# Two pairs of tiles streamed together, with the column sums on TensorE

## What was changed

- The retention keys and values of pairs 0 and 1 (eight sums, one per PSUM bank, the norm's and the states' banks included) are summed in the stream; the gate leaves the stream and becomes an ordinary job. The order is pair 0 chunk 0, the norm of pair 1, then chunk c of pair 0 before chunk c - 1 of pair 1.
- Pair 0's x is kept in `x0`, pair 1's rounded tokens in `h1`, both in the place of weights that come later; pieces 6 and 7 of the weights are split after the stream.
- For pairs 0 and 1 the squares are summed over k by TensorE too (24 one-column matmuls, in two halves), not by VectorE. The spread root is copied out of PSUM and applied by chunks.
- VectorE starts the modulation sums without waiting for the norm; five semaphores of this stage are used again by the next stage.
- Pair 1 has the stream's jobs taken out of its turn; the readers of keys and values of both pairs are moved into pair 0's turn, and the second stage's w_ada quarters are spread in another way.

```diff
-    STREAMED = JOBS[0:5]
+    FIRST_PAIRS = 2
+    STREAMED = JOBS[1:5]
+    STREAM = [(p, job) for p in range(FIRST_PAIRS) for job in STREAMED]
+    ORDER = STREAM + [(p, job) for p in range(PAIRS) for job in jobs_of(p)]
+    STREAM_BANKS = [6, 4, 3, 1, 0, 2, 7, 5]
+    QUARTERS_AT = [0] * POINTS + [1] * POINTS + [2, 3, 3, 3, 3, 3, 3, 2] * (PAIRS - 3)
+    H0_AT, H1_AT = (1, 2, 4, 6), (3, 5, 7, 8)
...
 (tensor)
             def sum_squares(g):
-                pe.wait_ge(halves, g + 1)
-                pe.wait_ge(xn_ready, g)
+                if g < FIRST_PAIRS:
+                    if g:
+                        pe.wait_ge(root_copied, g)
+                    for k in range(KT):
+                        if k % (KT // 2) == 0:
+                            pe.wait_ge(squared, 2 * g + k // (KT // 2) + 1)
+                        for c, (start, _) in enumerate(columns_of(PW)):
+                            last = pe.matmul(norm_col[:, c:c + 1], sq[:, k % (KT // 2), start:start + P], keep["ones"][:, 0:1],
+                                             start=(k == 0 and c == 0), stop=(k == KT - 1), skip_group_check=True)
+                        if k == KT // 2 - 1:
+                            last.then_inc(ssum_ready, 1)
+                    last.then_inc(ssum_ready, 1)
+                    return
...
+            def stream_chunk(p, c):
+                pe.wait_ge(w_lo, c + 1)
+                if p == 0:
+                    pe.wait_ge(h_lo, c + 1)
+                else:
+                    pe.wait_ge(h1_lo, c + 1)
+                    pe.wait_ge(root_copied, 2)
+                for k in range(c * CK, (c + 1) * CK):
+                    for job in STREAMED:
...
             sum_squares(0)
             spread_norms(0)
-            pe.wait_ge(wg_lo, 1)
+            stream_chunk(0, 0)
+            sum_squares(1)
+            spread_norms(1)
+            for c in range(1, CHUNKS):
+                stream_chunk(0, c)
+                stream_chunk(1, c - 1)
+            stream_chunk(1, CHUNKS - 1)
+            retention_state(0)
+            pe.wait_ge(wg_lo, 1)
...
 (vector)
-            sum_tiles(0)
-            sum_modulation(0)
-            average(0)
-            sum_modulation(1)
-            normalise(0)
             for c in range(CHUNKS):
+                sum_modulation(2 * c)
+                if c == 0:
+                    average(0)
+                sum_modulation(2 * c + 1)
+                finish_modulation(c)
+                if c == 0:
+                    copy_root(0)
+                normalise_chunk(0, c)
+                split_weights(c)
+                split_chunk(0, c)
+                if c == 1:
+                    average(1)
+                    copy_root(1)
                 if c:
-                    sum_modulation(2 * c)
+                    normalise_chunk(1, c - 1)
+                    split_second(c - 1)
...
-            sum_half(1, 0)
+            normalise_chunk(1, CHUNKS - 1)
+            split_second(CHUNKS - 1)
...
 (scalar)
+            for c in range(CHUNKS):
+                if c == 0:
+                    split_weights(0)
+                modulate_chunk(0, c)
+                round_chunk(0, c)
+                if c == 0:
+                    square(1)
+                else:
+                    split_weights(c)
+                    modulate_chunk(1, c - 1)
+                    round_second(c - 1)
```

More of the change, by code:

```diff
@@ L212, in other_tokens @@
             w_raw = [raw0, raw1]
+        with (nc.sbuf_tensor("oth_w0_place", [P, 2, 2, KT, W], F32R), nc.sbuf_tensor("oth_x0", [P, KT, PW], F32) as x0,
+              nc.sbuf_tensor("oth_x0_rest", [P, 2 * KT * W - KT * PW], F32),
+              nc.sbuf_tensor("oth_h1", [P, 2, KT, 2 * P], F32R) as h1):
+            pass
         w = [m.sb(f"w{i}", [P, 2, 2, KT, W], F32R) for i in range(2)]
@@ L267, in other_tokens @@
         first_loaded, wg_loaded, logit_loaded = m.sem("first_loaded"), m.sem("wg_loaded"), m.sem("logit_loaded")
-        half_loaded = [m.sem(f"half_loaded{i}") for i in range(2)]
+        x1_loaded, rope1_loaded = m.sem("x1_loaded"), m.sem("rope1_loaded")
+        root_copied, scaled_chunk, h1_hi, h1_lo = (m.sem(n) for n in ("root_copied", "scaled_chunk", "h1_hi", "h1_lo"))
         w_loaded = [m.sem(f"w_loaded{i}") for i in range(PIECES)]
@@ L291, in other_tokens, with number, bank_at, rkpre_of @@
         s_loaded, s_stored, s_step = m.sem("s_loaded"), m.sem("s_stored"), m.sem("s_step")
-        def job_number(p, i):
-            return len(JOBS) * p + i
+        def number(p, job):
+            return ORDER.index((p, job))
         def read_of(p, job):
[L298 to L301, removed]
+            if (p, job) in DVE_READS:
+                return dve_read, DVE_READS.index((p, job)) + 1
+            return act_read, ACT_READS.index((p, job)) + 1
+        def bank_at(p, job):
+            i = BANK_OF[(p, job)]
+            if i < BANKS:
+                return acc[:, i, :]
+            return norm_ps[:, :] if i == BANKS else st_ps[:, i - BANKS - 1, :, :].rearrange("p h e -> p (h e)")
+        def rkpre_of(tile):
+            return early_rk[tile] if tile < 2 * FIRST_PAIRS else rkpre
+        def quarters_of(i):
+            return range(sum(QUARTERS_AT[:i]), sum(QUARTERS_AT[:i + 1]))
         def piece_memory(i):
@@ L385, in load_x @@
                     sp.dma_start(x[:, :, :], a["x_own"]).then_inc(x_loaded, 16)
[L387 to L391, removed]
             def load_quarters(i):
-                for q in range(2 * i, min(2 * i + 2, QUARTERS)):
+                for q in quarters_of(i):
                     c, part = divmod(q, D // QUARTER)
@@ L500, in _, with square @@
         def _(act):
-            def square(g, halves_=(0, 1)):
-                at = columns(g)
-                for c in halves_:
+            def square(g):
+                at, src = columns(g), x0 if g == 0 else x
+                for c in range(2):
                     if g == 1:
-                        act.wait_ge(half_loaded[c], 32)
+                        act.wait_ge(x1_loaded, 16)
                     else:
@@ L508, in square @@
                     act.wait_ge(ssum_ready, 2 * g + c)
-                    act.activation(sq[:, :, 0:width(g)], x[:, c * KT // 2:(c + 1) * KT // 2, at], ACT.Square).then_inc(squared, 1)
+                    if g == 2 and c == 0:
+                        act.wait_ge(roped, 2 * FIRST_PAIRS)
+                    act.activation(sq[:, :, 0:width(g)], src[:, c * KT // 2:(c + 1) * KT // 2, at], ACT.Square).then_inc(squared, 1)
             def split_weights(i):
@@ L514, in split_weights, with modulate_chunk @@
                 act.activation(hi, raw_, ACT.Copy).then_inc(w_hi, 1)
[L516 to L523, removed]
+            def modulate_chunk(g, c):
+                src = x0 if g == 0 else x
+                if g < FIRST_PAIRS:
+                    act.wait_ge(scaled_chunk, (H0_AT, H1_AT)[g][c])
+                    act.wait_ge(gain_step, 2 * (c + 1))
+                else:
+                    act.wait_ge(xn_ready, g + 1 - FIRST_PAIRS)
+                for k in range(c * CK, (c + 1) * CK):
+                    last = act.activation(src[:, k, columns(g)], src[:, k, columns(g)], ACT.Identity, scale=keep["gain1"][:, k:k + 1],
@@ L524, in modulate @@
                                           bias=keep["mod"][:, k:k + 1])
-                    if k % CK == CK - 1:
-                        last.then_inc(h_ready, 1)
-                        after(k // CK)
+                last.then_inc(h_ready, 1)
+            def modulate(g):
+                for c in range(CHUNKS):
+                    modulate_chunk(g, c)
             def round_chunk(p, c):
                 k = slice(c * CK, (c + 1) * CK)
-                act.wait_ge(h_ready, CHUNKS * p + c + 1)
@@ L555, in _, with logarithms, decays @@
             square(0)
+            def logarithms():
+                act.wait_ge(logit_loaded, 16)
+                act.activation(lgabs[:, :], logit[:, :], ACT.Abs).then_inc(lg_act, 1)
+                act.wait_ge(lg_act, 1)
+                act.activation(lgabs[:, :], lgabs[:, :], ACT.Exp, scale=-1.0).then_inc(lg_act, 1)
+                act.wait_ge(lg_act, 2)
+                act.activation(lgabs[:, :], lgabs[:, :], ACT.Ln, bias=1.0).then_inc(lg_act, 1)
+            def decays():
+                act.wait_ge(const_loaded, 16 * 5)
+                act.wait_ge(lg_dve, 2)
+                for d in range(2):
+                    for h in range(HEADS):
+                        g = keep["lg"][:, 4 * d + h:4 * d + h + 1]
+                        act.activation(wboth[:, d, h, :], dist[:, d, :], ACT.Exp, scale=g).then_inc(lg_act, 1)
+                        act.activation(cdec[:, 4 * d + h:4 * d + h + 1], count[:, d:d + 1], ACT.Exp, scale=g).then_inc(cdec_ready, 1)
@@ new lines, in _ @@
+            for c in range(CHUNKS):
+                if c == 0:
[8 more added lines that the diff above has]
+                    round_second(c - 1)
+                if c == 2:
```

(141 more changed lines are left out.)

253 lines of the change are left out of this document (134 added, 119 removed).

## The computation

```python
mod = (jax.nn.silu(cond) @ w_ada + b_ada)[:, None, :]
sh1, sc1, g1, sh2, sc2, g2 = jnp.split(mod, 6, axis=-1)
h = rms_norm(x, norm1_g) * (1 + sc1) + sh1
proj = h @ w_in                      # rq rk rv rg | mqk mv mo | mgate
rk = axial_rope(rk * HD_RET ** -0.5)
# scan over chunks of 128 tokens, of which the state is kept:
s_new = s * chunk_decay + einsum('bhsd,bhse->bhde', ki * to_end, vi)
# ... mLSTM keys: silu(centred_conv(mqk)), values mv, gates mgate
# then output projection, residual, squared-ReLU MLP, residual, final norm
```

## Where the time went without the edit

| | |
|---|---|
| median of three runs | 930.71 us |
| the profiled execution | 925.96 us, span of its slowest core (core 5) 923.5 us |
| spans of the eight cores | 908.1 to 923.5 us |
| TensorE busy | 839.9 us, 91% |
| VectorE busy | 578.8 us, 63% |
| ScalarE busy | 372.6 us, 40% |
| DMA | 126.34 MB, 137 GB/s over the span |
| core 5, 0 to 31.6 us | TensorE busy 2.86 us |
| core 5, 31.6 to 117 us | TensorE busy 68.59 of 85.4 us, mean granted clock 0.88 |
| core 5, 117 to 390 us | TensorE busy 273.0 of 273.0 us, granted clock 1.00 |

### Profiler output for the unedited kernel

How to read it: one execution, slowest core, us unless ns; L and a number is a source line. 1 busy time by engine, 2 the same in 40 slices (tenths; PEclk the granted TensorE clock), 3 DMA queues, 4 the chain that set the end, 5 groups by cost and what they waited for, 6 DMA issues and landing times. The chain is left out here.

```text
span 923.5 us, 13412 instructions; the slowest of 8 cores (908.1 to 923.5 us)
## 1 busy us (share of the span) xinstructions
PE 839.9 (91%) x5198; PEld 755.6 (82%) x5198; DVE 578.8 (63%) x1214; ACT 372.6 (40%) x637; POOL 21.0 (2%) x28
## 2 busy tenths in 40 slices
PE   0677799999999999999887989999699999999995
PEld 0557689898988889897576877878599999999995
DVE  4769646564656646478666785675556798734341
ACT  1553632343332433425742343443435655533330
POOL 1000000000000000000000000000000000000000
PEclk9979799999999999999989997999889999999997
DMA  8993322314141232242858622340545666455421
GB/s 229 304 310 110 98 81 75 116 58 133 58 136 49 82 103 79 96 128 88 251 153 215 212 69 69 95 149 16 180 148 171 217 228 206 141 179 155 151 83 52
DMA packets 60702, 126.34 MB, mean 137 GB/s; under 512 B 8216, under 2 KB 33432, under 8 KB 60000
## 3 DMA queue, kind: packets, MB, share of 16 engines
q1 hardware_dynamic: 60416, 125.38, 44.2%
q10 hardware_dynamic: 224, 0.12, 0.0%
HBM read 115.17 MB, written 10.17 MB: 136 GB/s over the span
## 5 line engine op out<-in xcount | busy, mean ns | idle before, releaser
L135 PE MATMUL oth_acc<-oth_w,oth_hT 128*128 128x512 f32 x336 | 135.2, 402 | 3.4 <-DVE oth_w L895 3.4
L136 PE MATMUL oth_acc<-oth_w,oth_hT 128*128 128x512 f32 x336 | 134.4, 400 | 0.0
L137 PE MATMUL oth_acc<-oth_w,oth_hT 128*128 128x512 f32 x336 | 134.3, 400 | 0.0
L135 PEld LDWEIGHTS oth_acc<-oth_w,oth_hT 128*128 128x128 f32 x336 | 64.7, 193 | 18.1 <-issue 3.0
L135 PE MATMUL mlp_acc<-mlp_fT,mlp_w 128*128 128x294 f32 x256 | 77.0, 301 | 0.0
L137 PEld LDWEIGHTS oth_acc<-oth_w,oth_hT 128*128 128x128 f32 x336 | 64.3, 191 | 15.4
L136 PE MATMUL mlp_acc<-mlp_hT,mlp_w 128*128 128x296 f32 x256 | 76.8, 300 | 0.0
L135 PE MATMUL mlp_acc<-mlp_hT,mlp_w 128*128 128x296 f32 x256 | 76.8, 300 | 0.0
L137 PE MATMUL mlp_acc<-mlp_hT,mlp_w 128*128 128x296 f32 x256 | 76.4, 299 | 0.0
L136 PEld LDWEIGHTS oth_acc<-oth_w,oth_hT 128*128 128x128 f32 x336 | 64.7, 193 | 14.2
L136 PE MATMUL mlp_acc<-mlp_fT,mlp_w 128*128 128x294 f32 x256 | 76.3, 298 | 0.0
(11 more groups left out here) (312 smaller groups left out, 1970.3 us busy)
## 6 DMA issues: line engine op xcount, KB each, us to landing
first_raw<-in_w_ff SPq DMA_DIRECT2D x32, 512.0 KB, 3.9
mlp_raw<-in_w_ff SPq DMA_DIRECT2D x32, 512.0 KB, 3.7
oth_ada<-in_w_ada SPq DMA_DIRECT2D x96, 128.0 KB, 2.2
own_w_raw<-in_w_heads SPq DMA_DIRECT2D x24, 512.0 KB, 4.3
oth_stage<-in_w_ada SPq DMA_DIRECT2D x8, 1024.0 KB, 13.4
x<-in_x_other SPq DMA_DIRECT2D x6, 1040.0 KB, 7.6
oth_w_raw<-in_w_in SPq DMA_DIRECT2D x8, 512.0 KB, 14.1
oth_w_raw<-in_w_in SPq DMA_DIRECT2D x4, 1024.0 KB
```

Source lines behind the costliest of these rows:

```text
L135: pe.matmul(acc, left(1, k), right(0, k), start=(first and k == 0), stop=False)
L136: pe.matmul(acc, left(0, k), right(1, k), start=False, stop=False)
L137: last = pe.matmul(acc, left(0, k), right(0, k), start=False, stop=(final and k == n - 1))
```

## A guess before measuring

TensorE was taken to bound the kernel once the first pair of tiles is through. Pair 2 would start at 156 us instead of near 161, a gain of 5 us with later stages unchanged: 926 us, range 910 to 941.

## On the chip

Change in run time: +4.9%.

The changed kernel took 962.48 us, median of four runs (959.67 to 979.12), against 924.59 us for the kernel before. Every ratio in this document is taken from undisturbed executions alone, so it is not the quotient of the two medians beside it; here it is 1.0486, with a 95% interval of 1.0425 to 1.0547. Measured again in a later session the changed kernel took 952.63 us against 919.02: 1.0359 (1.0325 to 1.0392). The forecast was 926 us and no change.

The account below looks back on a forecast made before the run.

Parts of the forecast that it names:

- The start of the stream: Pair 0's column sums on TensorE: 11 us in place of two VectorE reductions, stream starting about 33 us, as before.
- Pair 1's sums and norm: On TensorE's path between chunk 0 and chunk 1: 5.8 us of sums plus some 4 us of mean, root and spread.
- The step that failed: Joint stream of pairs 0 and 1: chunk 1 at about 50 us, then seven chunks of 5.5 us, to 89.
- the DMA share of 0.99: Stretch 40 to 60 us: weights and modulation arrive no faster than DMA at 0.99 busy; the change fetches the same bytes.
- The way to the other side: VectorE waiting for pair 1's root delays later chunks, pair 2's chain exposed 20 us more: 942 us; slower by over 2%, 0.08.
- The turns of pairs 0 and 1: After the stream: pair 0's rest 30 us, wait 5, gate 124; pair 1's rest 26, to 150; 6 of waits, 156.
- The later stages stay as they are: After pair 2's start, nothing changes, so the 5 us gain carries through to 926 us.

## Looking back

### Why the prediction was wrong

**The main cause.** The change made the kernel 33.6 us slower (952.6 against 919.0 us), through three of its parts, each priced by a run in which it was undone or done alone. (1) Streaming two pairs together costs 13.3 us: the kernel with only that part left took 932.5 us. Most of this is the order of ScalarE's work, as far as TensorE's timeline shows. ScalarE rounds a chunk's weights after it has modulated and rounded that chunk's tokens, VectorE stands 3.6 us in every chunk but the first waiting for them, and chunks come 16 to 18 us apart, where they came 8 to 14 us apart before. With that order alone reversed the gate of the core's own tokens came at 431.1 us and not at 442.9 on core 5; before the change it came at 427.2. The time of that kernel scattered too much to say how much of the 13.3 us it gives back. (2) The column sums on TensorE cost 10.4 us: without them the changed kernel took 942.3 us. (3) The new spread of the second modulation's quarters costs 9.8 us, or 12.9 us when put alone into the kernel before, which went from 919.1 to 932.0 us.

**The start of the stream: right, as far as it went.** Eight times the row of three one-column matmuls made 11 us for pair 0's sums, and a start at about 33 us. Measured: 5.25 + 1.22 + 5.28 = 11.8 us, and starts of 33 to 36 us. What was missed is that the change had other savings at that place, which the sums took away. VectorE no longer had to finish anything before the modulation, but it had summed only the first of the eight modulation pieces when it came to the mean of pair 0, and there it stood 11.1 us for TensorE (later session, core 5):

```profile
26.44 0.16 DVE L896 TENSOR_SCALAR oth_mean<-oth_norm 128x3 f32<-128x3 f32 x1 [11.14 <-PE oth_norm L740]
```

With VectorE's own reductions kept, the stream started at 26 to 29 us. Pair 1's sums and norm were put at 5.8 + 4 us and took 12.8: their second half took 5.28 us again and not half of 5.8. The LDWEIGHTS section of the Trainium skill's page "TensorE: Matmul & The Clock Gate" gives a load of P columns P/1.2 ns, which for 128 columns makes an estimate of 107 ns; the trace agrees for the group right behind matmuls (24 records in 2.73 us, 0.114 each) and not for the others (24 in 5.25 us, 0.22 each). In the first profile the granted clock around pair 1's halves was 1.00 for the fast group and 0.50 for the slow one; around pair 0's slow groups it shows 1.00, so these rows leave open what made them slow.

**The step that failed: TensorE was taken for the limit from pair 0's second chunk on ("chunk 1 at about 50, seven chunks of 5.5 follow, to 89").** In the later session, on core 5, that chunk came at 54.4 us, TensorE then waited for tokens before chunks 2 and 3 (2.8 and 6.7 us), and pair 0's gate came at 109.2 us. Of these 20 us, 4.4 were there at the second chunk and 9.5 are the two waits. Most of the rest is that the 512-wide matmuls at the start of chunks 1 and 3 followed each other after 0.43 us and not 0.23 for some 4 us, and that 2 us pass between the stream's last matmul and the gate. The forecast also read the kernel before wrongly. Its wait of 4.0 us at 51.0 us stands before the third chunk; the second had started at 40.5, so "about 50, as before" was already 10 us later than before:

```profile
40.47 0.28 PE L135 MATMUL oth_acc<-oth_hT,wg 128*128 128x260 f32 x1
```

The wrong ground was the DMA share of 0.99: that the same bytes arrive no faster was right, but nothing kept them from arriving slower. A slot for modulation is loaded when VectorE has summed the one before, and the weights of a chunk are issued behind it in the same queue. The queue of SyncE in the later session, core 5 (start, time in which the issues stood, work):

```profile
28.91 7.74 SPq L453 DMA_DIRECT2D oth_stage<-in_w_ada  x2
36.69 0.94 SPq L462 DMA_DIRECT2D oth_w_raw<-in_w_in  x2
38.56 22.39 SPq L453 DMA_DIRECT2D oth_stage<-in_w_ada  x2
60.99 0.94 SPq L462 DMA_DIRECT2D oth_w_raw<-in_w_in  x2
```

The weights of the last chunk were issued at 61 us, when the kernel before had issued its own at 37 on the same core:

```profile
37.24 1.11 SPq L428 DMA_DIRECT2D oth_w_raw<-in_w_in  x2
```

What held VectorE is seen in its timeline on core 5 of the changed kernel:

```profile
49.13 2.29 DVE L1018 TENSOR_TENSOR oth_w<-oth_w_raw,oth_w 128x2048 fp32r<-128x2048 f32 x1 [9.59 <-ACT oth_w L549]
54.57 0.43 DVE L901 COPY oth_sq<-oth_norm 128x260 f32<-128x260 f32 x1 [2.47 <-PE oth_norm L82]
57.56 0.69 DVE L927 TENSOR_TENSOR oth_h<-x,oth_h 128x512 fp32r<-128x512 f32 x1 [1.83 <-ACT oth_h L577]
67.49 2.29 DVE L1018 TENSOR_TENSOR oth_w<-oth_w_raw,oth_w 128x2048 fp32r<-128x2048 f32 x1 [3.65 <-ACT oth_w L549]
```

ScalarE had been kept from the second chunk's weights by the second half of pair 1's squares, which waited for TensorE's first column sums, which waited for the first chunk: a chain through three engines, at whose end VectorE stands 9.6 us, and in which none is busy enough to be called the limit.

**The way to the other side: the right place, the wrong wait.** The prediction named VectorE standing for pair 1's root. That wait was 2.5 us. The 9.6 us before it and the 3.65 us in each later chunk, for ScalarE, weren't seen, because ScalarE's new order in the diff was not laid beside the one before.

**The turns of pairs 0 and 1: two errors that cancel.** Pair 0's own turn was put at 30 us and a wait of 5, but no such wait came: it took 30.0. From pair 1's gate to pair 2's 26 + 6 = 32 us were forecast, since the load and norm of pair 2 lose their cover. It took 37.3 us on core 5. So pair 2's gate, forecast for 156 us, came at 176.4, and the stream alone had made it late. In the kernel with even quarters and the sums by VectorE the turn of pair 1 took 45.3 us, where more quarters stand ahead of pair 2's reductions. With the load of pair 2's x left out as well it took 39.5, so the load is 5.8 us of the chain there.

**"The later stages stay as they are": wrong.** The diff gives pair 0 no quarters, pair 1 one at a point, and pairs 2 to 5 up to three, and two buffers hold them. Pairs 2 to 5 took 54.8 to 56.7 us on core 5 instead of 51.8. VectorE waited 33.1 us for w_ada between 230 and 400 us, against 3.5 before, and TensorE waited behind it. Its largest waits from 180 to 455 us on core 5 (us in all, times, longest):

```profile
PE oth_acc L135 <- DVE oth_hT L920: 6.0, 4, 1.5
PE oth_norm L82 <- POOL oth_mean L1219: 3.5, 4, 1.2
```

From pair 2's gate to the own tokens' it took 279.3 us instead of 264.0. With two quarters at each point again it took 265.6. This term was wholly left out of the sum.

**What came back.** The own tokens' gate was 28.5 us late on this core (455.7 against 427.2) and 38.3 on the latest (469.0 against 430.7), and the time rose by 33.6. How the stages behind that gate take up or add to a core's delay was not tried.

### What to carry to other kernels

A stretch that DMA fills to 0.99 tells how fast data came there, not that it still will after a change: when a change reorders the engines that free the buffers, follow one buffer through its whole circle (load, sum, round, subtract, matmul) in the new order of each engine's queue, and put the work that needs only loaded data ahead of the work that waits for another engine. Work moved out of a busy start lands somewhere: count how many transfers a point then needs against the buffers it has. Here a third transfer through two buffers raised VectorE's waits for it from 3.5 to 33 us in a stretch of 170. TensorE being idle is no reason to hand it a reduction if two other engines then wait for its result, as VectorE did here for 11.1 us in front of the modulation, and ScalarE for 10.7 us for the buffer of the squares (later session, core 5). And before a wait in a timeline is put to a chunk, the matmuls ahead of it are worth counting.
